# All weights multiplied as loaded, in plain float32, with own tokens in two 64-column halves

### What does this kernel compute?

```python
h = rmsnorm(x, g_mix_pre)
q, k, v, logf, u, ga, gb = split_projection(h, w_in, b_f)      # one 2048 x 8208 product
a_out = forgetting_attend(q, k, v, cumsum(logf))               # 16 heads of 64
pooled = multi_scale_pool(history, u)                          # windows 2, 4, 8, 16
m = sigmoid(ga) * (a_out @ w_attn_up) + sigmoid(gb) * (pooled @ w_pool) * pool_scale
x = x + rmsnorm(m @ w_out, g_mix_post)
z = square(relu(rmsnorm(x, g_ffn_pre) @ w_ff1))                # 2048 -> 8192
y = x + rmsnorm(z @ w_ff2, g_ffn_post)                         # 8192 -> 2048
```

### Which lines change?

Weights are no longer split: every unit is multiplied as it landed, once, in plain float32, and so are the tokens. There are 12 load slots (14 after the last gate), and the buffers and instructions of the split are gone. Own tokens are 64 stationary columns (32 prompt, 16 sample, 16 of history or padding); the two 512-column halves of a panel go to partitions 0 to 63 and 64 to 127 of one bank. Values of the sample tokens take 32 stationary columns, four k-tiles on four groups of 32 partitions, added up by a later matmul. Gates, merge, norms and the residual work on token-major tiles (128 x 512); only q, the merged branches, the normed tokens and the squares are turned, by four transposes each. Gains along columns come as rows spread over the partitions by a small matmul. The order of the stream interleaves k, q, g and then v, u, g, g.

```diff
-RAWS = 6
-MORE = 4
-HIS = 4
+RAWS = 12
+MORE = 2
...
-    for g in range(4):
-        order += [("k", g), ("q", 2 * g), ("q", 2 * g + 1)]
-    for g in range(4):
-        order += [("k", 4 + g), ("u", 2 * g), ("u", 2 * g + 1)]
-    for v in range(8):
-
-        order += [("v", v)] + [("g", 4 * v + i) for i in range(4)]
+    for i in range(8):
+        order += [("k", i), ("q", i), ("g", i)]
+    for i in range(8):
+        order += [("v", i), ("u", i), ("g", 8 + 2 * i), ("g", 9 + 2 * i)]
+    order += [("g", 24 + i) for i in range(8)]
...
             def weights(u):
-                pe.wait_ge(lo_pool if lo_by_pool(u) else lo_dve, lo_count(u))
-                return w_hi[:, u % HIS, :], LO[SLOT[u]]
+                pe.wait_ge(raw_landed[SLOT[u]], 16 * landings(u))
+                return RAW[SLOT[u]]
...
                     for b in range(4):
                         cols = slice(kk * HALF + b * P, kk * HALF + (b + 1) * P)
-                        out = outs[b][:, 0:KTOK]
-                        pe.matmul(out, hi[:, cols], ht[:, k, 0, :], start=(k == 0), stop=False)
-                        pe.matmul(out, hi[:, cols], ht[:, k, 1, :], start=False, stop=False)
-                        last = pe.matmul(out, lo[:, cols], ht[:, k, 0, :], start=False, stop=(k == KD - 1))
+                        last = pe.matmul(outs[b][:, 0:KTOK], raw[:, cols], ht[:, k, 0:KTOK], start=(k == 0),
+                                         stop=(k == KD - 1))
...
                         for c in range(2):
                             cols = slice(kk * PANEL + c * HALF, kk * PANEL + (c + 1) * HALF)
-                            out = outs[c][0:rows, :]
-                            pe.matmul(out, stationary(k), hi[:, cols], start=(k == 0), stop=False)
-                            last = pe.matmul(out, stationary(k), lo[:, cols], start=False, stop=(k == nk - 1))
-                            if k == nk - 1:
-                                last.then_inc(full(job + str(c)), 1)
-                    if u not in CLOSES:
-                        last.then_inc(unit_used, 1)
+                            last = pe.matmul(out[c * BLK:(c + 1) * BLK, :], stationary(k), raw[:, cols],
+                                             start=(k == 0), stop=(k == nk - 1))
+                    last.then_inc(full(job) if u in CLOSES else unit_used, 1)
...
                     for t in range(2):
-                        tokens = slice(t * P, (t + 1) * P)
-                        pe.matmul(outs[t], ht[:, k, 0, tokens], hi[:, cols], start=(k == 0), stop=False)
-                        pe.matmul(outs[t], ht[:, k, 0, tokens], lo[:, cols], start=False, stop=False)
-                        last = pe.matmul(outs[t], ht[:, k, 1, tokens], hi[:, cols], start=False, stop=(k == KD - 1))
+                        last = pe.matmul(outs[t], ht[:, k, t * P:(t + 1) * P], raw[:, cols], start=(k == 0),
+                                         stop=(k == KD - 1))
                         if k == KD - 1:
                             last.then_inc(full(names[t]), 1)
-                    pe.matmul(outs[2], own(k), hi[:, cols], start=(k == 0), stop=False)
-                    last = pe.matmul(outs[2], own(k), lo[:, cols], start=False, stop=(k == KD - 1))
-                    if k == KD - 1:
-                        last.then_inc(full(names[2]), 1)
...
+                for g in range(GROUPS):
+                    last = pe.matmul(outs[2][g * 2 * QS:(g + 1) * 2 * QS, :], ht[:, 4 * j + g, SEQ:TOK],
+                                     raw[:, g * HALF:(g + 1) * HALF], start=(j == 0), stop=(j == 3))
...
-            def convert_to(n):
-
-                while done[0] < min(n, UNITS):
-                    u = done[0]
-                    done[0] += 1
-                    if not split(u):
-                        continue
-                    act.wait_ge(raw_landed[SLOT[u]], 16 * landings(u))
-                    if u >= HIS:
-                        wait_used(act, u - HIS)
-                    for cols in parts_of(u):
-                        nc.scalar.copy(w_hi[:, u % HIS, cols], RAW[SLOT[u]][:, cols]).then_inc(hi_ready, 1)
...
-            def result(half):
-
-                wait_full(act, f"ff2_{half}_0")
-                nc.scalar.copy(stage[0:2 * NT, half, 0:HALF], bank(f"ff2_{half}_0")[0:2 * NT, :]).then_inc(
-                    ff2_staged_act, 1)
...
+            wait_full(act, "ff2_0")
+            square(bank("ff2_0"), 2, 0)
+            wait_full(act, "ff2_1")
+            square(bank("ff2_1"), 2, 1)
             root(2)
```

More of the change, by code:

```diff
@@ L93 @@
 INDEX = {unit: n for n, unit in enumerate(ORDER)}
[L96 to L102 removed]
+X_BEFORE = (0, 1, 2, 3)
 assert len(X_BEFORE) == XCH
@@ L166 @@
-for _name, _job, _n, _panels in (("g", "g{}_1", 8, 4), ("up", "up{}_1", 4, 2), ("out", "out{}_1", 8, 2),
-                                 ("ff1", "ff1_{}_1", 8, 8)):
-    for _i in range(_panels):
[L169 to L182, removed]
+JOBS = {
[10 rows of a table added]
+}
+JOB = {name: (b, n) for b, names in JOBS.items() for n, name in enumerate(names)}
@@ L461, in _ @@
                 sp.wait_ge(y_ready, half + 1)
-                sp.dma_start(y_d[:, eight(half), :], gained[:, eight(half), :]).then_inc(y_stored, 16)
-            sp.wait_ge(y_stored, 32)
+                for c in range(2):
+                    sp.dma_start(y_d[c, :, half, :], normed[c * BLK:c * BLK + NT, half, :]).then_inc(y_stored, 16)
+            sp.wait_ge(y_stored, 64)
         @block.tensor
@@ L516, in keys, with columns @@
                     last.then_inc(unit_used, 1)
-            def columns(job, kind, u0, j0, j1, nk, stationary, rows=2 * NT):
-                outs = [claim(job + c) if j0 == 0 else bank(job + c) for c in ("0", "1")]
+            def columns(job, kind, u0, j0, j1, nk, stationary):
+                out = claim(job) if j0 == 0 else bank(job)
                 for j in range(j0, j1):
                     u = INDEX[kind, u0 + j]
-                    hi, lo = weights(u)
+                    raw = weights(u)
@@ L536, in columns @@
-                    if u not in CLOSES:
-                        last.then_inc(unit_used, 1)
-            def own(k):
-                return ht_own[:, k, :]
-            def gates(j0, j1):
-                for j in range(j0, j1):
-                    panel, unit = divmod(j, 8)
-                    columns(f"g{panel}_", "g", 8 * panel, unit, unit + 1, KD, own, P)
-            def turned(job, panel, sources, rows, select):
-                out = claim(job)
-                for source in sources:
-                    wait_read(pe, source)
-                for b in range(8):
-                    last = pe.matmul(out[:, b * NT:(b + 1) * NT], stage[0:rows, STAGE_HALF[panel], b * P:(b + 1) * P],
-                                     select, start=True, stop=True)
-                last.then_inc(full(job), 1)
@@ L566, in forget_rows, with gates, turn @@
+            def own(k):
+                return ht[:, k, OTHERS:TOK]
+            def gates(j):
+                panel, unit = divmod(j, 8)
+                columns(f"g{panel}", "g", 8 * panel, unit, unit + 1, KD, own)
+            def turn(job, source):
+                out = claim(job)
+                for b in range(4):
+                    last = pe.transpose(out[:, b * P:(b + 1) * P], source[:, b * P:(b + 1) * P], ident)
+                last.then_inc(full(job), 1)
             def forget_rows():
@@ L568, in forget_rows @@
                 pe.wait_ge(wf_ready, 1)
-                pe.wait_ge(ht_lo_ready, XCH)
                 for k in range(KD):
-                    for part in range(2):
-                        last = pe.matmul(out[0:2 * H, 0:KTOK], wf[:, k, :], ht[:, k, part, :],
-                                         start=(k == 0 and part == 0), stop=(k == KD - 1 and part == 1))
+                    g = k % GROUPS
+                    last = pe.matmul(out[g * 2 * H:(g + 1) * 2 * H, 0:KTOK], wf[:, k, :], ht[:, k, 0:KTOK],
+                                     start=(k < GROUPS), stop=(k >= KD - GROUPS))
                 last.then_inc(full("f_rows"), 1)
@@ L578, in forget @@
                 wait_read(pe, "f_rows")
-                pe.wait_ge(small_landed, 16)
                 for t, c0 in enumerate((0, P, T2)):
-                    last = pe.matmul(out[:, t * H:(t + 1) * H], f_rows[:, c0:c0 + P], c_small[:, C_SMALL["both"]],
-                                     start=True, stop=True)
+                    last = pe.matmul(out[:, t * H:(t + 1) * H], f_rows[:, c0:c0 + P], fold, start=True, stop=True)
                 last.then_inc(full("f"), 1)
-            for g in range(4):
-                keys(0, g)
-                if g == 2:
-                    token_sums()
-                pe.wait_ge(own_ready, 3 * g + 3)
-                columns("q", "q", 0, 2 * g, 2 * g + 2, KD, own, P)
-                if g == 2:
-                    forget_rows()
-                    token_columns()
-                elif g == 3:
-                    forget()
```

(131 more changed lines are left out.)

908 lines of the change are left out of this document (319 added, 589 removed), and 10 rows, old and new, of the table JOBS.

### What does the profiler show before the change?

How to read it: one execution, slowest core, us unless ns; L and a number is a source line. 1 busy time by engine, 2 the same in 40 slices (tenths; PEclk the granted TensorE clock), 3 DMA queues, 4 the chain that set the end, 5 groups by cost and what they waited for, 6 DMA issues and landing times.

```text
span 796.4 us, 8272 instructions; the slowest of 8 cores (781.1 to 796.4 us)
## 1 busy us (share of the span) xinstructions
PE 650.7 (82%) x2844; PEld 469.1 (59%) x2844; DVE 520.9 (65%) x324; ACT 441.8 (55%) x326; POOL 256.4 (32%) x79
## 2 busy tenths in 40 slices
PE   2888998999899989996578898767867777777784
PEld 2777986777777778632355565545645444544453
DVE  3997864845437553502678787787877998655665
ACT  4753544653746635303366657667576756655561
POOL 3322243222232313302042524334343554243320
PEclk9999999998899986987677877899889989989787
DMA  8988999777879997999889999999999999999970
GB/s 241 333 272 244 266 279 312 262 245 225 251 239 323 303 320 268 299 340 344 302 251 324 337 339 328 338 339 335 333 337 338 339 336 332 326 331 332 338 239 21
DMA packets 34616, 236.11 MB, mean 296 GB/s; under 512 B 4113, under 2 KB 5649, under 8 KB 6544
## 3 DMA queue, kind: packets, MB, share of 16 engines
q1 hardware_dynamic: 32256, 231.36, 89.6%
q10 hardware_dynamic: 1808, 2.13, 0.9%
q0 software_dynamic: 512, 2.10, 0.8%
HBM read 234.58 MB, written 0.99 MB: 296 GB/s over the span
## 4 chain that ended last, share of the span: by engine, by line
PE 41%; DMA 17%; POOL 12%; DVE 12%; ACT 10%; issue 8%; SPq 0%; DVEq 0%; ACTq 0%; POOLq 0%
PE ps L532 11%; PE ps L533 10%; ACT w_hi L917 8%; POOL w_lo L1454 7%; DMA w_raw<-w_ff 6%; DVE w_lo L1130 5%; POOL more_lo L1454 4%; DMA more_raw<-w_ff 3%; DMA own_raw<-w_ff 3%; PE ps L809 2%; DMA w_raw<-w_q 2%; PE ps L553 2%; PE ps L640 2%; DMA w_raw<-w_g 2%; DMA w_raw<-w_v 2%
## 5 line engine op out<-in xcount | busy, mean ns | idle before, releaser
L1130 DVE TENSOR_TENSOR w_lo<-w_raw,w_hi 128x2048 fp32r<-128x2048 f32 (+1 forms) x114 | 306.5, 2711 | 144.7 <-ACT w_hi L917 144.4
L917 ACT CAST w_hi<-w_raw 128x2048 fp32r<-128x2048 f32 (+1 forms) x148 | 277.4, 1893 | 158.2 <-PE ps L533 40.9
L1454 POOL TENSOR_TENSOR w_lo<-w_raw,w_hi 128x2048 fp32r<-128x2048 f32 x34 | 163.3, 4802 | 320.4 <-ACT w_hi L917 320.4
L532 PE MATMUL ps<-w_hi,h_t 128*96 128x512 f32 x256 | 117.9, 461 | 44.8 <-POOL w_lo L1454 20.1
L532 PE MATMUL ps<-w_hi,z_t 128*96 128x512 f32 x256 | 112.8, 440 | 45.2 <-POOL w_lo L1454 20.3
L1454 POOL TENSOR_TENSOR more_lo<-more_raw,w_hi 128x2048 fp32r<-128x2048 f32 x14 | 67.4, 4812 | 142.7 <-ACT w_hi L917 142.7
L917 ACT CAST w_hi<-more_raw 128x2048 fp32r<-128x2048 f32 x41 | 77.2, 1904 | 40.7 <-PE ps L533 16.6
L1130 DVE TENSOR_TENSOR more_lo<-more_raw,w_hi 128x2048 fp32r<-128x2048 f32 x27 | 75.5, 2821 | 29.2 <-ACT w_hi L917 29.2
L532 PEld LDWEIGHTS ps<-w_hi,z_t 128*96 128x96 f32 x256 | 46.1, 180 | 79.1 <-issue 60.6
L532 PEld LDWEIGHTS ps<-w_hi,h_t 128*96 128x96 f32 x256 | 49.7, 194 | 72.8 <-issue 52.6
L532 PE MATMUL ps<-w_hi,ht_own 128*128 128x512 f32 x192 | 76.7, 400 | 10.3 <-POOL w_lo L1454 7.0
(11 more groups left out here) (210 smaller groups left out, 858.3 us busy)
## 6 DMA issues: line engine op xcount, KB each, us to landing
w_raw<-w_ff SPq DMA_DIRECT2D x77, 1024.0 KB, 14.2
more_raw<-w_ff SPq DMA_DIRECT2D x38, 1024.0 KB, 14.2
w_raw<-w_g SPq DMA_DIRECT2D x32, 1024.0 KB, 9.9
own_raw<-w_ff SPq DMA_DIRECT2D x13, 1024.0 KB, 15.3
w_raw<-w_out SPq DMA_DIRECT2D x11, 1024.0 KB, 11.5
w_raw<-w_k SPq DMA_DIRECT2D x8, 1024.0 KB, 9.0
w_raw<-w_q SPq DMA_DIRECT2D x8, 1024.0 KB, 15.6
w_raw<-w_u SPq DMA_DIRECT2D x8, 1024.0 KB, 10.3
```

The source lines that it names most:

```text
L532: pe.matmul(out, stationary(k), hi[:, cols], start=(k == 0), stop=False)
L917: nc.scalar.copy(w_hi[:, u % HIS, cols], RAW[SLOT[u]][:, cols]).then_inc(hi_ready, 1)
L1130: nc.vector.tensor_tensor(LO[SLOT[u]][:, cols], RAW[SLOT[u]][:, cols], w_hi[:, u % HIS, cols], ALU.subtract).then_inc(lo_dve, 1)
L1454: nc.gpsimd.tensor_tensor(LO[SLOT[u]], RAW[SLOT[u]], w_hi[:, u % HIS, :], ALU.subtract).then_inc(lo_pool, 1)
```

### How fast was the old version?

| | us |
|---|---|
| time, median of 2 runs | 799.5 (793.77 to 805.23) |
| the profiled execution, its own time | 798.04 |
| span of the profiled execution, slowest core (6) | 796.4 |
| spans of the 8 cores | 781.1 to 796.4 |
| TensorE matmul busy | 650.7 (82%) |
| VectorE busy | 520.9 (65%) |
| ScalarE busy | 441.8 (55%) |
| GpSimd busy | 256.4 (32%) |

### What was predicted before the run?

The prediction took the weight transfers as the bound: 699 us of stream, 5 at the start, 10 lost while TensorE lags before the last gate and 18 after the last unit make 732 us, range 712 to 768.

### What happened to the run time?

The kernel now needs 6.2% less time.

The changed kernel takes 748.5 us in the median of 11 executions, beside 801.2 us before (10 executions). The ratio of the two is 0.938, with an interval from 0.932 to 0.943: about 50 us are gone. Run again beside the experiments, each set on a chip of its own, it read 0.956 [0.951, 0.962] and 0.955 [0.952, 0.957], about 760 us.

A forecast was written before the change was run, and what follows sets the result against it.

The forecast's parts named there:

- Weights set the pace: Whole kernel: the weight transfers are the limit, 236 MB at 338 GB/s, 699 us.
- A key unit takes half as long on TensorE as before: Key weights on TensorE: a 1 MB unit falls from 15 us (48 matmuls) to 8.4 us (16 plain float32 matmuls).
- TensorE's time up to the last gate: Up to the last gate: TensorE needs 240 us against 193 of transfers; twelve slots hold 37, the stream loses about 10.
- The end, 18 us after the last unit: Kernel end: the time after the last weight unit falls from 25 us to about 18 in token-major form.
- The conversions that TensorE waited on go away: Weight conversions on ScalarE, VectorE and GpSimd, on which TensorE waited, disappear; no size was given.
- The strongest way to the other side: TensorE, two thirds busy, gets half clock; own units take 3.5 us, not 3.1; about 800 us; no separate chance given.

### Why the prediction came out right, and where its steps failed

The direction and the range (732 us, 712 to 768) held: measured 748.5 us. The main cause of the gain is that the weight stream is held back less before the middle of the kernel. Twelve slots instead of six are worth 16 us: with the slots alone put back the kernel took 773 us where the changed one took 758 beside it. The conversion chain of ScalarE, VectorE and GpSimd (copy, subtract, and TensorE waiting for both) is worth 20 us: with it put back as well the kernel took 794.1 us, the same as the kernel before (794.3, ratio 1.001 with an interval from 0.998 to 1.003). The single plain product and the token-major gates, merge and norms together brought nothing that could be measured. The two sizes hold for parts put back in this order and explain all of the 36 us gained in that set. The first measurement gained about 50; the other 14 went with TensorE's granted clock, 1.00 there from 60 to 240 us, where TensorE is the limit, and about 0.93 in the later sets, and no run puts them back.

**Weights set the pace, 236 MB at 338 GB/s, 699 us.** Held. From 360 to 720 us the changed kernel moves 333 to 336 GB/s with every transfer engine full, and 236.15 MB at 336 are 703 us, 4 us more than forecast.

**A key unit takes half as long on TensorE as before (failed).** The prediction took a key unit (1 MB of key weights) for 15 us before, 48 matmuls times their mean duration of 0.31 us, and 8.4 us after. In the trace the matmuls overlap: one starts every 0.126 us, the 48 took 6.1 us, and the 16 plain ones take 7.5. A mean duration in the table of groups is not a pitch. The Trainium skill says the same (TensorE: Matmul & The Clock Gate, "Step-by-step: what each phase is for"): the drain of one matmul overlaps the fill of the next, so back to back they are spaced by their columns alone. The trace agrees in the overlap, 0.126 us apart at 0.29 us each; by the columns alone, 272 at 2.4 GHz, the spacing would be 0.113 us (an estimate by that page). The conclusion survived because the after side was priced from busy time and not from means, and only that side enters the sum.

**TensorE's time up to the last gate, 240 us, and 10 us lost by the stream behind it (failed: the stream lost 21).** The 240 us were 215 us for the weight units and 25 us for everything else. The 215 came out by luck: 64 units precede the end of the gates, not 56, with 48 of them for the core's own tokens, not 40, but each was cheaper than forecast (7.5 against 8.4 us for keys, 1.8 against 2.0 for own units). By the trace after, their matmuls were busy 218 us (own units, keys, and the two kinds of value matmuls):

```profile
L442 PE MATMUL ps<-w_raw,ht 128*64 128x512 f32 x384 | 90.1, 618 | 0.0
L425 PE MATMUL ps<-ht,w_raw 128*128 128x272 f32 x256 | 62.6, 404 | 15.2 <-DMA w_raw<-w_k 15.2
L522 PE MATMUL ps<-w_raw,ht 128*128 128x512 f32 x128 | 56.9, 597 | 0.0
L527 PE MATMUL ps<-w_raw,ht 128*32 128x512 f32 x64 | 8.5, 605 | 0.0
```

The last gate ended at 274 us. TensorE had begun only at 12 us and waited 3 us more, so it was busy for 259 us, and everything else (forget rows, scores, attention products, turns) took some 41 us, not 25. In the forecast's own sum, 64 units with tokens and caches are 73 MB, 218 us, and 5 us at the start; that leaves a lag of 51 us, 37 of them covered by the slots, and 14 us lost (an estimate). Integrated at 336 GB/s, the stream lost 21 us between 10 and 300 us; the stop described at the end of this section, some 7 us, would fill the difference. This is the term that was mis-sized most. That the loss is TensorE's lag and no slowness of the transfers was shown by leaving out 24 us of value matmuls: on a core with a granted clock of 0.90 to 0.98 the stream then ran at 337 to 341 GB/s from 60 to 240 us. The kernel took 733 us, set by cores with a lower clock, on which part of the loss stayed.

**The end, 18 us after the last unit.** It took about 16. From the last transfers, 703 + 5 at the start + 21 + 16 are 745 us, where the span was 743.8. Against the forecast of 732 the steps missed by +4, +11 and -2 us.

**The conversions that TensorE waited on go away.** Right, but the forecast named only the waits, and put a price on neither them nor the work. TensorE's idle time before 300 us fell from about 34 us to 15; 16 and 12 us of these lie before its first unit. The work of the three engines cost more than the waits for it. With the complete chain put back on six slots, the first matmul behind the gates and pooling came 20 us later in the mean of the eight cores (312.2 instead of 292.2 us): 6 us of idle time, for its first two units, and 14 us because TensorE did the same work at a lower granted clock (busy time times clock is 254 and 255 us, the busy time 293.4 and 279.7 us). With the chain's work but nobody waiting for it, the kernel took 783 us; with the waits but a sixteenth of the work, 780; with neither, 775 to 777. The work alone lowered the clock, on another chip (0.88 in the mean up to that matmul, beside 0.90 of the changed kernel), the waits alone did not (0.91). Why the complete chain lowered it further, to 0.87, stays open.

**The strongest way to the other side: half clock where TensorE is two thirds busy (did not come).** From 360 to 720 us the granted clock was 1.00, the 2.4 GHz level, in five of six stretches of 60 us and 0.97 in the other, at 36 to 40 busy us in each. The half clock came elsewhere, where TensorE was busy all the time with matmuls of 32 columns (the sample stream's attention weights times its cached and new values): 0.53 and 0.50, the 1.2 GHz level. Matmuls of that stretch (start, duration), and busy time by stretch after, all engines, in steps of 5 us:

```profile
258.91 1.06 PE L647 MATMUL ps<-pt_s,vc 128*128 128x32 f32 x4
259.90 0.63 PE L648 MATMUL ps<-pt_n,v_s 16*128 16x32 f32 x2
```

```profile
255.00:260.00 5.00, 5.00 (x22) 4.57 (x21) 0.00 (x0) 0.00 (x0) 0.00 (x0) 0.53 0.98 341
260.00:265.00 5.00, 5.00 (x20) 4.61 (x20) 0.00 (x0) 0.00 (x0) 0.00 (x0) 0.50 0.21 84
265.00:270.00 5.00, 5.00 (x15) 1.58 (x17) 0.00 (x0) 0.52 (x2) 0.55 (x1) 0.61 0.32 105
```

No weight unit is used up in this stretch, and with all slots full that stopped the stream: 84 and 105 GB/s for 10 us are some 7 of the 21 us lost.

### What carries over to other kernels?

When TensorE is behind a stream of loads for a while and the loads are the limit afterwards, the number of load slots is worth its length in load time at that point (here 6 x 3.1 us forecast, 16 measured), and memory freed by dropping a split may pay more than the dropped arithmetic. Price matmuls by the start-to-start distance in the order of time, not by their mean duration, and count the units before the turning point from the order of the stream. Put back the parts one by one until the old time returns; here two parts did, and showed that the rest of a large rewrite was neutral in sum. Where TensorE is never idle, add up its busy time times the granted clock: if that sum is unchanged, the work is the same and only the clock moved. And compare a core with the same core, as the two dies of one chip can differ.

### What did the runs show of the hardware?

In the stage in which all cores multiply without a pause (60 to 240 us), the same program was granted 1.00 of the clock on all cores in the first set and 0.91 to 0.95 in two later ones, each of these on a chip of its own. The kernel's ratio to the kernel before was 0.938 there and 0.955 to 0.956 here, and the busy time of TensorE up to the first up matmul grew from 264 to 282 us for the same work. Whether the chip or the occasion makes the difference, no run shows. Within one chip too, one die could be granted more: 0.97 to 1.00 and 0.94 to 0.95 with six slots. The transfers moved the other way: 335 to 337 GB/s in 420:700 in the first set, 340 to 343 in the two others.

In four-microsecond steps the lower clock is no even 0.91: it moves between 1.00 and 0.81 (the changed kernel in the last set, core 3, TensorE only):

```profile
104.00:108.00 4.00, 4.00 (x17) 0.81 0.96 332
108.00:112.00 4.00, 4.00 (x19) 0.95 0.99 346
112.00:116.00 4.00, 4.00 (x19) 1.00 0.98 322
116.00:120.00 4.00, 4.00 (x18) 0.84 1.01 354
120.00:124.00 4.00, 4.00 (x13) 0.81 0.97 338
```

The Trainium skill (TensorE: Matmul & The Clock Gate, "Seeing it yourself") tells of a peak-current limit that takes all cores of a die to 13/16 of the clock, 0.8125, under dense matmuls, depending on the data. The 0.81 agrees; that a third busy core triggers it, no run here shows. By the same section it holds while the load lasts. Here it did not: the clock went back to 1.00 between the rows of 0.81 while TensorE was busy all the time, and in the first set it stayed at 1.00. Busy vector engines beside TensorE went with more of it: 0.84 to 0.89 in three windows of 60 us, where it had been 0.93 without them.
